# Expert parts loaded as row halves with a semaphore each, and the down products taken row chunk by row chunk

**Profile.** The page is one execution under the profiler, slowest core; times in us unless marked ns, Lnnn a source line. Parts: engine busy times, 40 slices in busy tenths (PEclk is TensorE's granted clock), DMA queues, the critical chain, the costliest instruction groups (busy, mean ns, idle before and its releaser), DMA issues.

```text
span 459.1 us, 6973 instructions
## 1 busy us (share of the span) xinstructions
PE 440.4 (96%) x2770; PEld 303.5 (66%) x2770; DVE 253.8 (55%) x520; ACT 175.1 (38%) x282; POOL 62.5 (14%) x71
## 2 busy tenths in 40 slices
PE   7999999999999999999999999999999999998890
PEld 6889999999999999988855334443444335442230
DVE  5078979989996776996782313132322314131147
ACT  4177574546465877263662102011132101111035
POOL 8983930000000000000116100000000000000000
PEclk9999999999999999999999999999999999999996
DMA  7993543533455554999979999999999999999952
GB/s 239 293 335 143 185 177 139 181 125 119 180 184 184 185 183 157 407 421 353 357 301 379 420 423 420 423 421 420 420 422 420 423 420 423 423 420 420 420 227 91
DMA packets 39215, 140.96 MB, mean 307 GB/s; under 512 B 6744, under 2 KB 10993, under 8 KB 26896
## 3 DMA queue, kind: packets, MB, share of 16 engines
q1 hardware_dynamic: 37856, 138.72, 77.4%
q10 hardware_dynamic: 752, 1.58, 0.9%
q0 software_dynamic: 576, 0.23, 0.5%
HBM read 139.47 MB, written 1.05 MB: 306 GB/s over the span
## 4 chain that ended last, share of the span: by engine, by line
PE 72%; SPq 10%; DMA 7%; DVE 5%; ACT 3%; POOL 2%; issue 1%; DVEq 0%; ACTq 0%
PE bank L1165 20%; PE bank L1427 16%; SPq L486 10%; PE bank L1485 9%; DMA ring<-in_expert_w_down_dram 6%; PE bank L1306 5%; PE bank L1072 4%; PE bank L1295 4%; PE bank L1043 2%; PE bank L1381 2%; PE bank L1391 2%; POOL rounded L639 2%; PE bank L1287 2%; DVE rounded L1590 1%; DVE rounded L1585 1%
## 5 line engine op out<-in xcount | busy, mean ns | idle before, releaser
L1427 PE MATMUL bank<-ring,gates 128*64 128x512 f32 x512 | 113.5, 594 | 4.2 <-DMA ring<-in_expert_w_up_dram 2.6
L1165 PE MATMUL bank<-rounded 128*128 128x256 f32 x768 | 95.0, 284 | 0.0
L1165 PEld LDWEIGHTS bank<-rounded 128*128 128x128 f32 x768 | 92.8, 192 | 0.8 <-issue 0.7
L1427 PEld LDWEIGHTS bank<-ring,gates 128*64 128x64 f32 x512 | 36.3, 137 | 72.9 <-issue 67.0
L1485 PE MATMUL bank<-ring,gates 128*64 128x512 f32 x256 | 57.8, 597 | 0.1
L1634 DVE TENSOR_TENSOR rounded<-ring,rounded 128x1024 fp32r<-128x1024 f32 x32 | 37.0, 1221 | 8.3 <-ACT rounded L751 8.3
L1485 PEld LDWEIGHTS bank<-ring,gates 128*64 128x64 f32 x256 | 17.2, 136 | 33.6 <-issue 29.8
L2063 DVE TENSOR_TENSOR rounded<-bank,rounded 128x512 fp32r<-128x512 f32 x16 | 11.1, 692 | 45.5 <-ACT rounded L971 36.4
L751 ACT ACTIVATE rounded<-ring 128x1024 fp32r<-128x1024 f32 x32 | 31.2, 1056 | 4.5 <-PE bank L1072 4.5
L2051 DVE SCALAR_TENSOR_TENSOR gates<-gates,bank 128x512 f32<-128x512 f32 x8 | 6.0, 748 | 48.4 <-PE bank L1427 48.4
L1072 PE MATMUL bank<-rounded 128*128 128x256 f32 x240 | 29.8, 284 | 0.1
(11 more groups left out here) (293 smaller groups left out, 590.5 us busy)
## 6 DMA issues: line engine op xcount, KB each, us to landing
ring<-in_expert_w_gate_dram SPq DMA_DIRECT2D x32, 1024.0 KB, 17.9
ring<-in_expert_w_up_dram SPq DMA_DIRECT2D x32, 1024.0 KB, 18.4
ring<-in_expert_w_down_dram SPq DMA_DIRECT2D x32, 1024.0 KB, 19.7
ring<-in_w_in_dram SPq DMA_DIRECT2D x10, 2048.0 KB, 7.8
ring<-in_w_branch_dram SPq DMA_DIRECT2D x2, 2048.0 KB, 8.0
ring<-in_w_out_dram SPq DMA_DIRECT2D x2, 2048.0 KB, 10.2
ring<-in_w_in_dram SPq DMA_DIRECT2D x3, 1024.0 KB, 12.7
ring<-in_w_in_dram SPq DMA_DIRECT2D x1, 1280.0 KB, 9.8
```

The costliest lines, as they stand in the source:

```text
L1165: last = pe.matmul(bank[:, b, c * T:(c + 1) * T], w[wpart][:, k, at:at + P], hT_part[hpart][:, k, :], start=(k == 0 and hpart == wpart), s ...
L1427: done = pe.matmul(bank[CAP * e:CAP * e + CAP, part % 2, :], xg[:, FC * h + k, c:c + CAP], w[:, e, k * HALF:(k + 1) * HALF], start=(h == 0 ...
```

**Old kernel.**

| | before |
|---|---|
| median of three runs | 460.36 us (460.13 to 460.68) |
| profiled execution | 461.08 us, span 459.1 us, mean granted PE clock 0.991 of full speed |
| PE busy | 440.4 us, 96% of the span |
| DVE, ACT busy | 253.8 us, 175.1 us |
| read from HBM | 139.47 MB |
| chain that ended last | PE 72%, SP's DMA queue 10%, DMA 7% |

**Reference program.**

```python
def hier_moe(x, rg, rg_b, re, re_b, wg, wu, wd):
    ...
    out = jnp.zeros(t.shape, jnp.float32)
    for e in range(N_EXPERTS):          # 16
        h = jax.nn.silu(t @ wg[e]) * (t @ wu[e])      # wg, wu: 1024 x 512
        out = out + combine[:, e:e + 1] * (h @ wd[e]).astype(jnp.float32)   # wd: 512 x 1024
    return out.astype(x.dtype).reshape(B, S, D)
```

**Modification.** A part is still loaded by two DMAs of 1 MB. Now each takes one half of the part's rows for both experts: in the source a run of 4 KB for each expert and partition, in the slot 8 KB of a partition. Each half has a semaphore of its own (`s_slot` for the first, `s_rows` for the second). TensorE waits for a half just before the first product that reads it, and signals its end half by half; SyncE reloads each half of a slot on its own signal. The four products of a down part, which went over both row chunks for one half of the output columns and then for the other, now go row chunk by row chunk: `down(f, half)` multiplies chunk f with one half of the columns. The second half of the last chunk comes where `down(1, 1)` stood, behind the gather. Four semaphores that nothing used are removed.

```diff
@@ -274,6 +274,7 @@
         s_bf = sem("forget_bias_loaded")
         s_small = sem("small_params_loaded")
         s_slot = [sem(f"slot{i}_loaded") for i in range(RING)]
+        s_rows = [sem(f"slot{i}_second_expert_rows_loaded") for i in range(RING)]
         s_lnp = sem("ln_params_loaded")
         s_dkw = sem("dk_weights_loaded")
         s_brlo = sem("branch_split")
...
@@ -381,6 +379,9 @@
         m_cT = sem("combine_turned")
         m_cTo = sem("combine_turned_out")
         m_d0 = sem("expert_down_first_chunks_used")
+        m_g6 = sem("expert_gate_sixth_chunk_used")
+        m_u6 = sem("expert_up_sixth_chunk_used")
+        m_d2 = sem("expert_down_third_chunk_used")
         m_y0 = sem("expert_output_first_half_in_psum")
         m_y = sem("expert_output_in_psum")
         m_yhi = sem("expert_output_rounded")
...
@@ -466,7 +466,7 @@
 
         def expert_slot(s):
 
-            return ring[:, s, :].rearrange("p (e n) -> p e n", e=2)
+            return ring[:, s, :].rearrange("p (h e n) -> p h e n", h=2, e=2)
 
         def expert_part(pair, part):
 
...
@@ -477,13 +477,14 @@
 
 
         PART_USED = (m_g0, m_u0, m_g, m_u, m_d0, m_y)
+        EARLIER = (m_g0, m_u0, m_g6, m_u6, m_d0, m_d2)
 
         def load_part(eng, n, halves=range(2)):
 
             s = EXPERT_SLOT[n % RING]
-            src = expert_part(*divmod(n, 6))
-            for e in halves:
-                eng.dma_start(expert_slot(s)[:, e], src[:, e]).then_inc(s_slot[s], 8 * 2)
+            src = expert_part(*divmod(n, 6)).rearrange("p e (h n) -> p e h n", h=2)
+            for h in halves:
+                eng.dma_start(expert_slot(s)[:, h], src[:, :, h]).then_inc((s_slot, s_rows)[h][s], 16)
 
 
         @block.sync
...
@@ -542,8 +543,12 @@
 
                 for n in range(first, BODY * 6):
                     before, bpart = divmod(n - RING + BODY * 6, 6)
-                    sp.wait_ge(PART_USED[bpart], body * BODY + before - BODY + 1)
-                    load_part(sp, half * BODY * 6 + n)
+                    for h in range(2):
+                        if bpart in (0, 1, 4):
+                            sp.wait_ge(PART_USED[bpart], body * (2 * BODY) + 2 * (before - BODY) + 1 + h)
+                        else:
+                            sp.wait_ge((EARLIER, PART_USED)[h][bpart], body * BODY + before - BODY + 1)
+                        load_part(sp, half * BODY * 6 + n, (h,))
 
             load_pairs(0, 0, RING)
             load_pairs(1, 1, 0)
...
@@ -1407,27 +1412,29 @@
                             if t == TB - 1 and part is h1lo:
                                 done.then_inc(m_xg if k % 2 else m_x0, 1)
 
-            def slot_weights(body, load):
+            def slot_weights(body, load, h):
 
                 s = EXPERT_SLOT[load % RING]
-                each = BODY * 6 // RING
-                pe.wait_ge(s_slot[s], body * (32 * each) + FIRST[s] + 32 * (load // RING + 1))
-                return expert_slot(s)
+                each = 16 * (BODY * 6 // RING)
+                pe.wait_ge((s_slot, s_rows)[h][s], body * each + (0 if h else FIRST[s]) + 16 * (load // RING + 1))
+                return expert_slot(s)[:, h]
 
             def expert_part_product(body, j, part):
 
                 group = body * (BODY // 2) + j // 2
                 h = part // 2
-                w = slot_weights(body, 6 * j + part)
                 for k in range(FC):
+                    if k % 2 == 0:
+                        w = slot_weights(body, 6 * j + part, k // 2)
                     if part % 2 == 0:
                         pe.wait_ge((m_xga, m_xgd)[k // 2], group * 4 + 2 * h + k % 2 + 1)
                     for e in range(2):
                         c = P * (j % 2) + CAP * e
                         done = pe.matmul(bank[CAP * e:CAP * e + CAP, part % 2, :], xg[:, FC * h + k, c:c + CAP],
-                                         w[:, e, k * HALF:(k + 1) * HALF],
+                                         w[:, e, k % 2 * HALF:(k % 2 + 1) * HALF],
                                          start=(h == 0 and k == 0), stop=(h == 1 and k == FC - 1))
-                done.then_inc(PART_USED[part], 1)
+                    if k % 2:
+                        done.then_inc((EARLIER, PART_USED)[k // 2][part], 1)
 
             gather_first()
             expert_part_product(0, 0, 0)
...
@@ -1477,21 +1484,24 @@
                     pe.wait_ge(m_ylo, it * 2 + 2)
                     merge(j + 1, 1)
 
-                    def down(half, part):
-
-                        w = slot_weights(body, 6 * j + 4 + part)
-                        for f in (2 * part, 2 * part + 1):
-                            for e in range(2):
-                                done = pe.matmul(bank[CAP * e:CAP * e + CAP, 5 + half, :],
-                                                 hexT[:, f * P + CAP * e:f * P + CAP * e + CAP],
-                                                 w[:, e, f % 2 * D + half * HALF:f % 2 * D + (half + 1) * HALF],
-                                                 start=(f == 0), stop=(f == FC - 1))
+                    def down(f, half):
+
+                        w = slot_weights(body, 6 * j + 4 + f // 2, f % 2)
+                        for e in range(2):
+                            done = pe.matmul(bank[CAP * e:CAP * e + CAP, 5 + half, :],
+                                             hexT[:, f * P + CAP * e:f * P + CAP * e + CAP],
+                                             w[:, e, half * HALF:(half + 1) * HALF],
+                                             start=(f == 0), stop=(f == FC - 1))
                         return done
 
                     pe.wait_ge(m_hTo, it + 1)
                     down(0, 0)
-                    down(1, 0).then_inc(m_d0, 1)
-                    down(0, 1).then_inc(m_y0, 1)
+                    down(0, 1).then_inc(m_d0, 1)
+                    down(1, 0)
+                    down(1, 1).then_inc(m_d0, 1)
+                    down(2, 0)
+                    down(2, 1).then_inc(m_d2, 1)
+                    down(3, 0).then_inc(m_y0, 1)
                     if j % 2:
                         pe.wait_ge(m_disp, (group + 2) * TB)
                         pe.wait_ge(m_acc, it * 4 + 4)
...
@@ -1500,7 +1510,7 @@
                         else:
                             gather(0)
                             gather(1)
-                    down(1, 1).then_inc(m_y, 1)
+                    down(3, 1).then_inc(m_y, 1)
 
                 if not last:
                     pe.wait_ge(m_acc, (body + 1) * (4 * BODY) + 2)
```

More of the change, by code:

```diff
@@ L312, in hybrid_trunk_kernel @@
         s_relu_used = sem("indexer_relu_used")
-        s_sel = sem("selection_done")
         s_ls = sem("log_sigmoid_steps")
@@ L330, in hybrid_trunk_kernel @@
         s_poolo = sem("pool_branch_ready")
-        s_glu = sem("glu_padded")
         s_conv = sem("convolution_done")
@@ L360, in hybrid_trunk_kernel @@
         s_tot = sem("expert_totals_in_psum")
-        s_tab = sem("tables_ready")
         s_np = sem("passes_known")
@@ L391, in hybrid_trunk_kernel @@
         s_pch = sem("gpsimd_chain")
-        s_ach = sem("scalar_chain")
         s_sum = sem("output_half_row_sums_ready")
```

**Estimate beforehand.** The prediction took the DMA stream of expert weights to set the end. An earlier start (-1.8), shorter end (-1.9) and lower rate (+2.1) summed to -1.6 us: 458.8 us, range 456.2 to 462.0.

**Outcome.** The kernel now needs 0.7% more time.

The changed kernel takes 463.9 us (median of 4 runs, 463.6 to 464.29) beside 460.5 us for the kernel before: a ratio of 1.007, 95% interval 1.0056 to 1.0085. It is slower by 3.4 us. The forecast was 458.8 us, within 456.2 to 462.0.

The account below looks back on a forecast made before the run.

Parts of the forecast that it names:

- What bounds the stage: Expert stage: the stream of weights at 421 GB/s sets the end; extra waits and signals of TensorE hide behind it.
- The earlier start: First reload of the expert stage: a half is signalled 1.8 us earlier, and the whole stream moves by that.
- The loss of rate: Expert weight stream: 4 KB runs at an estimated 410 GB/s would cost 5.2 us; about 2 us was expected.
- The end: Behind the last 1 MB load: only chunk 3 remains, blocks of 1.94 us and 1.89 us halve, 1.9 us off.
- The sum: Whole kernel: -1.8 - 1.9 + 2.1 = -1.6 us, giving 458.8 us; faster 0.58, same 0.22, slower 0.20.
- the way to slower: Expert stream: the full fixed cost a run applies, 460.4 - 3.7 + 5.2 gives 461.9 us; slower overall 0.20.

**Why the prediction was wrong.**

The forecast was 458.8 us, 1.6 us less than before; the kernel took 463.9 us. The main cause of the outcome is the length of the runs that a load is made of, the stretches of bytes that lie together. The new split cuts the expert weights into runs of 4 KB where they were runs of 8 KB, and the DMA stream that sets the end of the expert stage falls from 421 to 408 or 409 GB/s. With the kernel before and only its runs cut to 4 KB the time rose from 460.63 to 466.47 us; with the whole change but runs of 8 KB it fell to 458.3 us. The two parts, +5.8 and -2.3 us, add up to +3.5 us, and the change measured +3.4 us.

Point by point:

- **What bounds the stage: right.** The prediction held that the stream of weights sets the end and that waits and signals of TensorE do not. In all kernels here the chain's last long link is the last down load, and what follows its landing takes 16.3 to 17.4 us. TensorE is close behind, though, which the prediction did not say: its waits for loads in the expert stage came to 3.4 us before, and with the whole change but runs of 8 KB to 0.7 us. By these waits, an estimate, a still earlier or faster stream would win at most about 0.7 us more unless the products get shorter too.
- **The earlier start: right.** It foresaw that signalling half a part moves the first reload, and so the stream, by 1.8 us. The reload is issued 1.7 us earlier, and with 8 KB runs the last load lands 441.77 - 439.87 = 1.9 us earlier.
- **The loss of rate: right in kind, wrong in size, and this is the step that failed.** The prediction worked out from the 2 KB runs of another weight a price of 5.2 us, with 410 GB/s for 4 KB. It then charged only 2.1 us, arguing that those 2 KB rows also lie apart in HBM and that the window began and ended inside transfers. The runs showed the full price: the stream took 5.4 us longer in the changed kernel, and the kernel before with nothing but 4 KB runs took 5.8 us longer. The first argument gave no reason for a smaller price: with 8 KB that lie together in HBM, written as two pieces of 4 KB, the rate was 408 GB/s and the time 467.06 us. Nor does the second halve the price: slices of 2 us from 180 to 190 us of the trace before hold 406, 398, 387, 388 and 394 GB/s, 395 on the mean, and by that rate a run costs 7 ns in place of 8 and the stream 4.5 us, an estimate. The measured rates of 8 KB and 4 KB give 16 x 8192 / 421 = 311 ns for a run of 8 KB and 16 x 4096 / 409 = 160 ns for one of 4 KB, so 2 x 160 - 311 = 9 ns for each additional piece. 40 streamed parts have 10240 additional pieces, 640 on each of 16 engines: 5.8 us.
- **The end: half as large.** It took 1.9 us off, half of two blocks of products. The measured gain behind the last landing is 1.0 us. The first block's half accounts for 0.9 us of it (17.3 to 16.5 us with the old order of these products, which halves the first block alone); the second block runs beside a chain through ACT, DVE and a merge that is nearly as long, and halving it too took only 0.2 us more, 16.5 to 16.3 us. With the old order the time was 464.04 us against 463.9 us, the same within the spread of the runs.
- **The sum.** The prediction's -1.8 (start) - 1.9 (end) + 2.1 (rate) = -1.6 us should have been -1.8 - 1.0 + 5.8 = +3.0 us; the profiled spans differ by 2.7 us and the medians by 3.4 us. Even the way to slower that it gave, 461.9 us with the full price of 5.2 us, charged 0.6 us too little for the rate and gave 0.9 us too much for the end.

The Trainium skill, "DMA: Bandwidth & Descriptors", section "Why small descriptors are slow (HBM only)", names a fixed overhead of about 3 cycles a packet inside the engine, beside one cycle for each 32 bytes. The trace agrees that there is a fixed cost a packet, but not with its size: by that figure two pieces of 128 + 3 cycles stand against one of 256 + 3, an estimate of 1.2% from that page, and 421 to 409 GB/s is 2.9%.

What stays open: whether the 9 ns a piece arise in reading HBM, in writing SBUF or in the engine between them. The kernels here parted the pieces on one side or the other; the profile counts the same packets of 4 KB in each and does not tell the sides apart. Nor was it run whether a split by expert, which keeps runs of 8 KB, with the products in an order to match, gives right results at the 458.3 us of the whole change with 8 KB runs.

**What to carry to other kernels.**

When the DMA engines are full, count the runs a load is made of and price a cut of them by rows of the same trace: here one extra piece cost 9 ns on its engine, which the whole stream pays, while the finer signals that the cut allowed pay once, at the start and at the end. If a price can be worked out from rows, charge it in full unless a row shows why it should be less. Before halving a block at the end of a chain, look at what runs beside it: a second way of nearly the same length keeps the end where it was.

**What the runs showed of the hardware.**

In a saturated stream runs of 4 KB are slower than runs of 8 KB: 408 to 409 GB/s against 421 GB/s, with 389 to 390 GB/s for the 2 KB runs of the output weights. It is enough that one side of a transfer is cut: 8 KB that lie together in HBM but go to two places in a partition count as two packets (51503 in all, as with row halves) and cost at least as much, 467.06 us beside 466.47 us.
